# Modulation weights loaded in wider rows, and four modulation units moved to the passage after the first FFN

### Which function is being tuned?

```python
mod_ctx = (jax.nn.silu(c_ctx)[None] @ w_ada[l] + b_ada[l]).reshape(1, N_MOD, D_MODEL)
mod_lat = (jax.nn.silu(c) @ w_ada[l] + b_ada[l]).reshape(bd, N_MOD, D_MODEL)
...
def trunk_layer(x, mod, p, ml_state, ssm_state, n_seg):
    h = adaln_in(x, g[0], sh(0), sh(1))          # rmsnorm(x, g) * (1 + scale) + shift
    x = x + 0.5 * sh(2) * rmsnorm(swiglu(h, p['w_gate'][0], p['w_up'][0], p['w_down'][0]), g[1])
    h = adaln_in(x, g[2], sh(3), sh(4))
    mix, new_ml, new_ssm = hybrid_mixer(h, p, ml_state, ssm_state, n_seg)
    x = x + sh(5) * rmsnorm(mix, g[3])
    h = adaln_in(x, g[4], sh(6), sh(7))
    x = x + 0.5 * sh(8) * rmsnorm(swiglu(h, p['w_gate'][1], p['w_up'][1], p['w_down'][1]), g[5])
```

### Which lines change?

The 16 first units become two of 1024 columns and four of 512. A piece stays 512 KB, but is one tile of 128 inputs in rows of 4 KB, or two tiles in rows of 2 KB, in place of four tiles in rows of 1 KB. Shift and scale units now alternate, each wide unit is transposed and stored in one go, and the nine early main pieces are loaded and used later in the start. The lead keeps two units of six, both as sums units on VectorE. Four units go as one unit of 1024 columns to the passage: eight pieces between the sums of `y1` and of `x1`, eight behind the latter, and the filler matmuls there (20 and 34) become 8. Their loads stand behind the first three pieces of the gate stage. The wait of the load queue for the token loads goes, and `y` is cleared in four parts.

```diff
 ADA_FIRST = KT
-ADA_LEAD = 6
+ADA_LEAD = 2
 ADA_STEPS = {"first": 0, "loop": 4, "early": 2}
-ADA_MIX = 2
+ADA_PASS, ADA_MIX = 4, 2
 FFN_PARTS = [[("first", 0, 1), ("loop", 1, FFN_IT - 1)], [("first", 0, 1), ("early", 1, 4), ("loop", 5, FFN_IT - 5)]]
 UNIT_LOOP = ADA_FIRST + ADA_LEAD
-UNIT_SUMS = UNIT_LOOP - 1
+UNIT_SUMS = ADA_FIRST
 UNIT_MIX = UNIT_LOOP + 4 * (FFN_IT - 1)
-UNIT_LATE = UNIT_MIX + ADA_MIX
+UNIT_LATE = UNIT_MIX + ADA_PASS + ADA_MIX
 OPS_PIECE = 2 * PK
 OPS_UNIT = OPS_PIECE * U
 
 
 SPREAD_END = "amamamm"
-LEAD_BODY = "aaaaaamaaaamaaaaaaaaaaam" + SPREAD_END
+LEAD_BODY = "mmaaaaam" + SPREAD_END
...
-        return spread(main, ada_units(ADA_LEAD, ADA_LEAD - 1) if part == "first" else ada_units(4, 0), LEAD_BODY if part == "first" else LOOP_BODY)
+        return spread(main, ada_units(ADA_LEAD, 0) if part == "first" else ada_units(4, 0), LEAD_BODY if part == "first" else LOOP_BODY)
...
-START_LOAD = {5: ("g", 0, 0), 6: ("u", 0, 0), 7: ("g", 1, 0), 8: ("g", 0, 1), 9: ("u", 0, 1), 10: ("g", 1, 1),
-              12: ("g", 0, 2), 13: ("u", 0, 2), 14: ("g", 1, 2)}
-START_MAIN = {(v + 1, 2): piece for v, piece in START_LOAD.items()}
-START_PAIRS = {4: 0, 5: 1, 6: 2, 8: 3, 10: 4, 12: 5, 14: 6}
+WIDE = [(0, 4, 0), (4, 4, 8), (8, 2, 4), (10, 2, 12), (12, 2, 6), (14, 2, 14)]
+WIDE_OF = {v: (h, c) for v, h, c in WIDE}
+ADA_PIECES = [(v, q) for v, h, _ in WIDE for q in range(4 * h)]
+GROUP_PIECES = [(kind, s, q) for q in range(U - 1) for kind, s in (("g", 0), ("u", 0), ("g", 1))]
+MAIN_LOAD = (32, 36, 40, 44, 48, 52, 55, 57, 59)
+MAIN_EXEC = (37, 41, 45, 49, 53, 57, 60, 63, 63)
 START_PIECES, START_ORDER = [], []
-for v in range(ADA_FIRST):
-    START_PIECES += [("a", v, q) for q in range(U)] + [piece for at_, piece in START_LOAD.items() if at_ == v]
-    for q in range(U):
-        START_ORDER += [("a", v, q)] + [piece for at_, piece in START_MAIN.items() if at_ == (v, q)]
+for n, (v, q) in enumerate(ADA_PIECES):
+    START_PIECES += [("a", v, q)] + [piece for at_, piece in zip(MAIN_LOAD, GROUP_PIECES) if at_ == n]
+    START_ORDER += [("a", v, q)] + [piece for at_, piece in zip(MAIN_EXEC, GROUP_PIECES) if at_ == n]
 START_AT = {piece: p for p, piece in enumerate(START_PIECES)}
-N_START = len(START_LOAD)
-GATE_PIECES = spread([("x", n, q) for q in range(U) for n in (-1, 0)] + [("x", n, q) for n in range(1, XBC_T // 2) for q in range(U)], ada_units(ADA_MIX), U * "m" + ADA_MIX * U * "am" + (XBC_T // 2 - ADA_MIX) * U * "m")
+N_START = len(GROUP_PIECES)
+MIX_ADA = [("a", ADA_PASS + k, q) for k in range(ADA_MIX) for q in range(U)]
+GATE_PIECES = spread([("x", n, q) for q in range(U) for n in (-1, 0)] + [("x", n, q) for n in range(1, XBC_T // 2) for q in range(U)], MIX_ADA, U * "m" + ADA_MIX * U * "am" + (XBC_T // 2 - ADA_MIX) * U * "m")
+PASS_PIECES = [("a", 0, q) for q in range(4 * ADA_PASS)]
+GATE_ORDER = PASS_PIECES + GATE_PIECES
+GATE_PIECES = GATE_PIECES[:AHEAD] + PASS_PIECES + GATE_PIECES[AHEAD:]
...
+PREPARE = [("t", 0), ("w", 0), ("t", 1), ("w", 1), ("t", 2), ("t", 3), ("w", 2), ("w", 3), ("w", 4), ("t", 4), ("t", 5), ("w", 5), ("w", 6), ("w", 7), ("w", 8),
+           ("t", 6), ("w", 9), ("t", 7), ("w", 10)]
+CLEAR_AT = (2, 3, 6, 7)
+FIRST_TILE = 2
+X_LOAD = 0
...
+                def load_rows(p, unit, q, h):
+
+                    n = PK // h
+                    load(p, w_ada[:, n * q:n * q + n, PC * unit:PC * (unit + h)], tiles=n)
...
-                    if p == 3:
-                        sp.wait_ge(x_loaded, 32)
-                    load(p, block_of(w_ada, ADA_START[v] * PC, q) if kind == "a" else block_of(w_gate[0] if kind == "g" else w_up[0], PC * v, q))
+                    if p == X_LOAD:
+                        sp.dma_start(x_tok[:, 0, :], A["x_prompt"][0]).then_inc(x_loaded, 16)
+                        sp.dma_start(x_tok[:, 1:3, :], A["x_sample"][0].rearrange("(c p) n -> p c n", p=P)).then_inc(x_loaded, 16)
+                    if kind == "a":
+                        load_rows(p, WIDE_OF[v][1], q, WIDE_OF[v][0])
+                    else:
+                        load(p, block_of(w_gate[0] if kind == "g" else w_up[0], PC * v, q))
...
+                    h = ada_wide(unit)
+                    n = PK // h
+                    wait_raw(pe, p)
                     if q == 0:
-                        if unit in (0, 1):
+                        if unit in (WIDE[0][0], WIDE[1][0]):
                             pe.wait_ge(ada_clear, 1)
-                        if unit >= 2:
-
-                            pe.wait_ge(ada_done, unit if unit == UNIT_MIX else unit - 1)
-                    for k in range(PK):
-                        last = pe.matmul(ada_bank(unit)[32 * k:32 * k + 2, 0:PC], cT[:, PK * q + k, :],
-                                         w_raw[:, p % NR, k * PC:k * PC + PC], start=(q == 0), stop=(q == U - 1))
+                        else:
+
+                            pe.wait_ge(ada_done, ada_free(unit))
+                    for s in range(PK):
+                        last = pe.matmul(ada_bank(unit)[32 * s:32 * s + 2, 0:PC], cT[:, n * q + s // h, :],
+                                         w_raw[:, p % NR, s * PC:s * PC + PC], start=(q == 0), stop=(q == KT // n - 1))
                     last.then_inc(pe_piece, 1)
...
-                    if name in ("y1", "y2"):
+                    if name == "y2":
                         stay_awake(WAKE_Y)
...
+                pending = None
+                for n, (v, q) in enumerate(ADA_PIECES):
+                    ada_piece(START_AT["a", v, q], q, v)
+                    if pending is not None:
+                        ada_columns(pending)
+                        pending = None
+                    if q == 4 * WIDE_OF[v][0] - 1:
+                        pending = v
+                    if n == U - 1:
+
+                        pe.wait_ge(vec_loaded, 16 * N_VEC)
+                        pe.wait_ge(vec_ready, 1)
+                        vectors((0, 1, 2, 3))
+                    if n == len(ADA_PIECES) - 1:
+                        ada_columns(pending)
+                    for at_, (kind, s, part) in zip(MAIN_EXEC, GROUP_PIECES):
+                        if at_ == n:
                             pe.wait_ge(xT_ready, KT)
                             pe.wait_ge(x_rows, 1)
                             unit_piece(START_AT[kind, s, part], part, 4 * s if kind == "g" else 2, fresh=0)
...
+                def pass_pieces(q0, q1):
+                    for p, kind, n, q in GATE_STEPS:
+                        if kind == "a" and n == 0 and q0 <= q < q1:
+                            ada_piece(p, q, UNIT_MIX)
+
                 ffn(0)
+                pass_pieces(0, NR)
                 for k in range(KT):
                     square_sum("x1", k)
-                stay_awake(WAKE_X)
+                pass_pieces(NR, 4 * ADA_PASS)
+                stay_awake(WAKE_PASS)
...
+                for kind, k in PREPARE:
+                    if kind == "t":
+                        first_tiles(k)
+                    else:
+                        make_hi(MAIN[k])
...
+                for v, h, c in WIDE:
+                    ada_rows_out(START_AT["a", v, 4 * h - 1], v)
+                    if v == WIDE[1][0]:
                         dve.wait_ge(x_spread, 1)
                         dve.wait_ge(xT_ready, KT)
                         dve.tensor_copy(x_root_rows, ROOT_BANK[:, 0:TOK]).then_inc(x_rows, 1)
                         dve.wait_ge(x_rows, 1)
-                    if v:
-                        ada_store(v - 1, t0=2 * ADA_START[v - 1])
-                    if v == 0:
-                        dve.wait_ge(vec_tr, 2)
-                        for c0, c1 in ((0, 124), (128, 188)):
-                            dve.tensor_copy(vecT[:, c0:c1], psum[4][:, c0:c1])
-                        dve.tensor_copy(vecT[:, V_BADA:V_CCTX], psum[4][:, V_BADA:V_CCTX]).then_inc(vec_ready, 1)
-                        dve.wait_ge(vec_ready, 2)
-                    if v in START_PAIRS:
-                        first_tiles(START_PAIRS[v])
-                    ada_rows_out(START_AT["a", v, U - 1], v)
-                ada_store(ADA_FIRST - 1, t0=2 * ADA_START[-1])
-                first_tiles(KT // 2 - 1)
+                    ada_store(v, t0=2 * c)
+                    if c >= KT // 2:
+                        first_tiles(2 * c - KT, 2 * h, v + h)
...
+                ada_rows_out(next(p for p, *piece in GATE_STEPS if piece == ["a", 0, 4 * ADA_PASS - 1]), UNIT_MIX)
```

More of the change, by code:

```diff
@@ L112, in sum_events @@
         if kind == "b" and q == U - 1:
-            for m, what in ((done + 1, "sums"), (done + 2, "cols")):
+            lag = 2 if part == "first" and s == 0 else 1
+            for m, what in ((done + lag, "sums"), (done + lag + 1, "cols")):
                 events.setdefault(m, []).append((what, s))
@@ L172 @@
     N_PE[START_AT[piece]] = n + 1
+for n, piece in enumerate(GATE_ORDER):
+    N_PE[P_GATES + GATE_PIECES.index(piece)] = N_PE[P_GATES - 1] + n + 1
 N_B = counts(lambda p: KINDS[p] == "b")
@@ L182 @@
```

(167 more changed lines are left out.)

### Where does the old version spend its time?

How to read it: one execution, slowest core, us unless ns; L and a number is a source line. 1 busy time by engine, 2 the same in 40 slices (tenths; PEclk the granted TensorE clock), 3 DMA queues, 4 the chain that set the end, 5 groups by cost and what they waited for, 6 DMA issues and landing times.

```text
span 3150.3 us, 49149 instructions
## 1 busy us (share of the span) xinstructions
PE 3077.9 (98%) x17867; PEld 2902.5 (92%) x17867; DVE 1364.4 (43%) x3032; ACT 963.1 (31%) x1192; POOL 1814.9 (58%) x890
## 2 busy tenths in 40 slices
PE   7899999999999999999999999999999999999998
PEld 3689999999999999789999999899999999999997
DVE  3255655566556665686753353513343111100114
ACT  2222222222222223434342233432222323222221
POOL 2356555655556555556865445576565666666663
PEclk9999999999999999999999999999999999999999
DMA  9966656675666655345444544245554644444442
GB/s 330 339 220 220 202 191 205 201 229 188 196 201 225 200 194 179 131 137 158 140 134 124 123 115 155 68 127 190 177 164 143 149 150 127 127 127 127 126 127 92
DMA packets 519204, 532.26 MB, mean 169 GB/s; under 512 B 29275, under 2 KB 493635, under 8 KB 518211
## 3 DMA queue, kind: packets, MB, share of 16 engines
q1 hardware_dynamic: 483136, 509.67, 51.6%
q10 hardware_dynamic: 35971, 21.27, 2.5%
HBM read 519.12 MB, written 9.66 MB: 168 GB/s over the span
## 4 chain that ended last, share of the span: by engine, by line
POOL 38%; issue 28%; PE 26%; DVE 4%; DMA 2%; ACT 1%; POOLq 1%; SPq 0%; DVEq 0%; ACTq 0%
POOL w_lo L2350 36%; PE banks L722 7%; PE banks L723 7%; PE banks L724 7%; POOL hid_lo L2370 2%; DVE HB L2067 1%; PE banks L787 1%; PE banks L748 1%; DMA w_raw<-in_w_ada_dram 1%; DMA w_raw<-in_ffn_w_gate_dram 1%; PE banks L1143 0%; PE banks L1163 0%; DVE AM L2005 0%; POOLq L2349 0%; PE banks L1148 0%
## 5 line engine op out<-in xcount | busy, mean ns | idle before, releaser
L2350 POOL TENSOR_TENSOR w_lo<-w_raw,w_hi 128x1024 fp32r<-128x1024 f32 x668 | 1600.1, 2401 | 1077.5 <-ACT w_hi L1239 1077.3
L722 PE MATMUL banks<-xn_hi,w_hi 128*128 128x384 f32 x3936 | 1340.9, 341 | 18.7 <-POOL w_lo L2350 13.5
L724 PE MATMUL banks<-xn_hi,w_lo 128*128 128x384 f32 x3936 | 1320.0, 335 | 0.0
L723 PE MATMUL banks<-xn_lo,w_hi 128*128 128x384 f32 x3936 | 1319.9, 335 | 0.0
L1239 ACT ACTIVATE w_hi<-w_raw 128x1024 fp32r<-128x1024 f32 x668 | 705.3, 1059 | 1502.7 <-PE banks L724 712.7
L722 PEld LDWEIGHTS banks<-xn_hi,w_hi 128*128 128x128 f32 x3936 | 742.4, 189 | 39.2 <-issue 24.3
L723 PEld LDWEIGHTS banks<-xn_lo,w_hi 128*128 128x128 f32 x3936 | 742.4, 189 | 3.9 <-issue 2.9
L724 PEld LDWEIGHTS banks<-xn_hi,w_lo 128*128 128x128 f32 x3936 | 741.9, 188 | 0.0
L1708 DVE SCALAR_TENSOR_TENSOR banks<-w_raw,cT,banks 128x256 f32<-128x256 f32 x1372 | 550.4, 482 | 0.3
L1786 DVE TENSOR_TENSOR AM<-AM,banks 128x384 f32<-128x384 f32 x88 | 44.8, 550 | 615.4 <-PE banks L724 615.4
L722 PE MATMUL banks<-hid_hi,w_hi 128*128 128x384 f32 x704 | 237.9, 338 | 3.1 <-POOL hid_lo L2370 3.1
(11 more groups left out here) (264 smaller groups left out, 1835.0 us busy)
## 6 DMA issues: line engine op xcount, KB each, us to landing
w_raw<-in_w_ada_dram SPq DMA_DIRECT2D x288, 512.0 KB, 5.3
w_raw<-in_ffn_w_gate_dram SPq DMA_DIRECT2D x176, 512.0 KB, 3.7
w_raw<-in_ffn_w_up_dram SPq DMA_DIRECT2D x176, 512.0 KB, 3.7
w_raw<-in_ffn_w_down_dram SPq DMA_DIRECT2D x176, 512.0 KB, 3.8
w_raw<-in_w_in_dram SPq DMA_DIRECT2D x104, 512.0 KB, 3.7
w_raw<-in_w_out_dram SPq DMA_DIRECT2D x32, 512.0 KB, 3.6
HB<-row_wait ACTq DMA_DIRECT2D x12, 512.0 KB, 4.8
x_wait<-xT ACTq DMA_DIRECT2D x1, 3072.0 KB, 11.4
```

The source lines that it names most:

```text
L722: pe.matmul(out, wh, hi, start=start, stop=False)
L723: pe.matmul(out, wh, lo, start=False, stop=False)
L724: return pe.matmul(out, w_lo[:, w, off:off + P], hi, start=False, stop=stop)
L2350: pool.tensor_tensor(w_lo[:, slot(p), :], w_raw[:, p % NR, :], w_hi[:, slot(p), :].bitcast(F32), ALU.subtract).then_inc(w_lo_ready, 1)
```

### How fast was the old version?

| | before |
|---|---|
| median of 3 runs | 3152.8 us (3151.32 to 3153.66) |
| the profiled execution | 3152.16 us, span 3150.3 us |
| TensorE matmul busy | 3077.9 us, 98% of the span |
| VectorE, ScalarE, GpSimd busy | 1364.4, 963.1, 1814.9 us |
| DMA, first two of 40 slices of the span | 330 and 339 GB/s; mean of the span 169 GB/s |

### Did it help?

Change in run time: -0.46%.

The changed kernel takes 3139.2 us (median of 5 runs, 3135.09 to 3141.51), against 3153.66 us for the kernel before in the same set (3151.32 to 3155.2): a ratio of 0.9954, with a 95% interval of 0.9943 to 0.9965. It is 14.5 us faster, about half of what was forecast. The profiled execution of the changed kernel has a span of 3137.1 us, 13.2 us shorter than before.

What follows compares the result with a forecast made beforehand. Loads were taken to bound the first 175 us, TensorE from 180 us. Moving 16 pieces saves 24 to 30 us, less a few microseconds for VectorE and 0 to 3 in the passage: 3126 us, 27 less, range 3115 to 3137.

Steps and rivals of the forecast that it cites:

- The start is bound by its loads, and they are over near 126 us: First 175 us: loads bind at 342 to 349 GB/s; in the changed kernel about 42 MB are in at some 126 us.
- Wider rows had been counted for little: Loads of the start: wider rows may speed them, but little was counted, as no row showed their rate under full load.
- an end near 172 us: Lead of the kernel before: strips end near 172 us, with five main pieces behind them.
- as said (193): Lead of the kernel before: five main pieces behind the strips put its end near 193 us.
- Nine main pieces of 4.0 us remain after the start: Lead of the changed kernel: after loads end at some 126 us, nine main pieces of 4.0 us end it near 163 us.
- a few microseconds off for the ring: Shorter lead: a few microseconds less gain, as load buffers come free behind VectorE's 64 operations.
- VectorE's 31 us of sums: Shorter lead: VectorE has 64 operations of 482 ns, 31 us, and load buffers come free behind them.
- The passage costs 0 to 3 us: After FFN1: 16 moved pieces' 10 us of TensorE replace filler, 24 us of loads fit under some 35 us of norms.
- the danger that had been named: Mixer's first weights find eight buffers full of modulation pieces: 24 us of loads exposed, clock falls, near 3160 us; slower 0.04.
- the 27 us of the sum: Whole kernel: 24 to 30 us from the lead, less a few for VectorE, passage 0 to 3: 27 us less.

### Why was the prediction right in direction and wrong in size?

The kernel became 14.5 us faster (3139.2 us, ratio 0.9954); 3126 us had been forecast, 27 us less, with a range of 3115 to 3137 us that just missed it. The main cause of the shortfall is the lead of the first FFN, the seven FFN weight pieces behind the start: two queues that the forecast did not follow hold TensorE up there, 8.6 us by the traces. One is the order in which ScalarE and GpSimd split weight pieces; the other is the ring of eight load buffers, in which pieces wait that VectorE multiplies and sums (sums pieces). With the next two weight pieces split ahead of the FFN's hidden rows and three of VectorE's sums pieces done ahead of its product, the changed kernel takes 3128.34 us; with either edit alone it takes 3138.33 or 3138.88 us. Each delay hides behind the other.

- **The start is bound by its loads, and they are over near 126 us.** This held in its total: the last early row of the modulation units that TensorE multiplies (strips) is copied at 125.2 us. That was in part luck, as the parts were other than said. Wider rows had been counted for little, but they moved 401 GB/s where rows of 1 KB moved 349, and the changed kernel with its rows cut to 1 KB copied that row at 129.9 us and took 3146.14 us, 6.9 us more. So nearly half of the gain came from the rows; that the rest came from moving the four units is a subtraction, as no run left them in place. From 80 to 100 us the rate fell to 284 GB/s, so the DMA was not the only limit there.
- **In the kernel before, the strips of the lead were put at an end near 172 us.** They ended at 163.3 us; TensorE then waited 4.3 us for split weights and ran its five last weight pieces from 169.1 us. The end, 192.4 us, was as said (193), but not by that path: this was luck.
- **Nine main pieces of 4.0 us remain after the start, so the lead ends near 163 us, with a few microseconds off for the ring.** This is the step that failed: the lead ended at 175.4 us. From the last strips row to the end it took 50.1 us, not 37. The surplus of 13 us is made up, but for some tenths, of 1.8 us of waiting for normed tiles, 5.5 us of waiting for split weights, about 3.1 us of a slower clock behind that, 1.4 us because a piece takes 4.15 us (24 matmuls at 0.173 us), and 0.9 us at the start. That VectorE's 31 us of sums keep ring buffers was named, but the term was too small, and it was taken as a matter of VectorE's total work. What counted was order: VectorE sat idle for 8.8 us in front of a product while the sums behind it held six of eight buffers. That ScalarE and GpSimd split the lead's third piece only behind the hidden rows was not seen at all; before, TensorE had ten strips pieces to do at that place, and taking them out of the lead laid the wait open.
- **The passage costs 0 to 3 us.** This held: the kernel was 17.1 us ahead when the norm of `x1`, the input of the mixer, was formed, and 14.7 us at the first strips row of the mixer's gate stage, so 2.4 us were lost. The loads ran at 406 GB/s in the idle stretch, and the danger that had been named, 24 us of loads laid open, did not come. TensorE now idles 3.62 us in front of the mixer's first matmul, against 1.59 us before, and its clock falls to 0.66 in the next 5 us. That matmul still starts 17.1 us sooner; 1.6 us are lost in the matmuls right behind it, and 0.8 us from 1293 to 1296 us, where the moved unit is transposed. Less filler is the likely reason for the longer idle time: the filler matmuls behind the `x1` sums went from 68 records (7.75 us) to 16 (2.05 us) beside the eight pieces (3.63 us). No run isolated it.
- **The rest of the way.** In the profiled executions 13.2 of the 14.7 us arrive at the end. The 1.5 us go in the mixer, from 1490 to 1500 us, where TensorE's granted clock is 0.83 and 49 matmuls are recorded; before, the same stretch (1505 to 1515 us) had 1.00 and 57. With the next two weight pieces split early it had 1.00 and 58 behind the same idle time of 1.0 us, so this loss differs from one execution to the next; why stays open. Runs of the changed kernel differ by up to 6.4 us.

With the two queues out of the way the kernel is 25.0 us faster than before (3128.34 against 3153.37 us), close to the 27 us of the sum. That agreement is partly luck: the rows' 7 us were not in the sum, and in the traced execution 2.9 us of the 11.5 us by which the lead ended sooner came from an earlier end of the start, which neither edit touches.

What the slower clock cost is read from stretches of the changed kernel around the hole (in each line: the stretch, its length, busy us and instructions of TensorE, its weight loads, VectorE, ScalarE and GpSimd, then TensorE's granted clock, the DMA's share and GB/s):

```profile
144.50:150.60 6.10, 0.65 (x4) 0.33 (x2) 5.42 (x14) 2.88 (x4) 4.23 (x4) 0.95 0.03 4
150.60:153.00 2.40, 2.31 (x7) 2.32 (x8) 2.40 (x7) 0.00 (x0) 2.36 (x2) 0.50 0.65 208
153.00:155.00 2.00, 2.00 (x7) 2.00 (x7) 2.00 (x6) 0.00 (x0) 0.00 (x0) 0.50 0.59 190
155.00:157.00 2.00, 2.00 (x8) 2.00 (x8) 2.00 (x6) 0.94 (x1) 0.00 (x0) 0.56 0.34 93
157.00:159.00 2.00, 2.00 (x14) 2.00 (x13) 2.00 (x6) 0.12 (x1) 1.81 (x1) 1.00 0.72 241
159.00:161.00 2.00, 2.00 (x13) 2.00 (x12) 2.00 (x7) 0.00 (x0) 0.59 (x1) 1.00 0.52 130
```

After the idle stretch the granted clock is 0.50, the 1.2 GHz level, to about 157 us: 22 matmuls in 6.4 us. At 1.00, 27 go in 4 us, so 22 would have taken 3.3 us; the fall cost about 3.1 us. TensorE is shown as busy through both, and only the count and the clock column tell them apart. The Trainium skill, page "TensorE: Matmul & The Clock Gate", Part 1, says that idle time takes TensorE's clock from 2.4 to 1.2 GHz and that busy time brings it back. These stretches agree: the clock is 0.50 behind 5.5 us of idle time and 1.00 from 157 us on.

### What carries over to other kernels?

When work that filled an engine is taken out of a stretch, list what every other engine does there in program order: a wait that the filler covered becomes the new limit, and a sum of that engine's remaining work doesn't see it. Where two in-order queues feed the same engine, undo their delays together as well as one by one, since either edit alone can show next to nothing (0.9 and 0.3 us here) and the pair 10.9 us. A ring shared by several consumers is as slow as the consumer whose pieces stand oldest in it, so ask when that consumer starts, not only how much it has to do.

### What did the runs show of the hardware?

Row length mattered more than expected: with the queue full, pieces of 512 KB came at 349 GB/s in rows of 1 KB, in the kernel before and in the changed kernel with its rows cut to 1 KB, and at 401 GB/s where most rows were of 4 KB. The Trainium skill, page "DMA: Bandwidth & Descriptors", Specifications, puts line rate at transfers of 512 B and more; the runs here differ from that, and they decide: rows of 1 KB were 13% short of the rate with the wide rows ((401 - 349) / 401).
